# The first tile's key scores are read from the copy in SBUF instead of by way of DRAM

**Trace summary.** One profiled execution on the slowest core, in us unless ns is written; L12 is line 12 of the kernel. 1 busy time (PEld: TensorE's weight loads), 2 busy tenths in 40 slices (PEclk: granted clock), 3 DMA queues, 4 the chain that ended last, 5 costly groups with the idle time before them and its releaser, 6 DMA issues.

```text
span 3523.5 us, 25260 instructions
## 1 busy us (share of the span) xinstructions
PE 2820.5 (80%) x7958; PEld 1430.2 (41%) x7958; DVE 2299.5 (65%) x5613; ACT 557.5 (16%) x1113; POOL 1439.8 (41%) x1120
## 2 busy tenths in 40 slices
PE   8999999966768777788888877777777777777777
PEld 6777877622333333333333333333223322223232
DVE  1464153545539776666777788777777777777775
ACT  3332322201001110111111111111111111111110
POOL 3334422332225343444444444444444444444442
PEclk9999999987889998999998999999999999999999
DMA  4223313597678999999999999999999999999996
GB/s 166 77 96 118 127 66 135 195 402 282 273 311 364 420 421 420 403 376 399 384 381 371 408 416 420 421 421 421 420 421 420 421 421 420 421 421 421 419 415 251
DMA packets 194134, 1194.87 MB, mean 339 GB/s; under 512 B 20680, under 2 KB 38352, under 8 KB 60752
## 3 DMA queue, kind: packets, MB, share of 16 engines
q0 software_dynamic: 147456, 1073.81, 73.9%
q1 hardware_dynamic: 46544, 119.45, 9.3%
HBM read 1172.19 MB, written 20.98 MB: 339 GB/s over the span
## 4 chain that ended last, share of the span: by engine, by line
DMA 43%; PE 37%; DVE 15%; issue 4%; ACT 1%; POOL 0%; SPq 0%; DVEq 0%; ACTq 0%
DMA rows<-in_experts,index 34%; PE banks L882 18%; DMA scores<-key_scores 6%; PE banks L651 5%; PE banks L708 4%; PE banks L709 4%; PE banks L710 4%; DVE rows L1361 3%; DMA key_scores<-scores_out 3%; DVE diag L1338 1%; DVE ind L1162 1%; DVE ind L1155 1%; DVE rest L1156 1%; DVE val L1159 1%; PE banks L664 1%
## 5 line engine op out<-in xcount | busy, mean ns | idle before, releaser
L882 PE MATMUL banks<-rows,diag 128*128 128x512 f32 x4096 | 1946.3, 628 | 658.6 <-DVE diag L1338 658.5
L603 POOL DMA_INDIRECT rows<-in_experts,index x1024 | 1214.9, 1186 | 1589.5 <-PE banks L882 1471.6
L882 PEld LDWEIGHTS banks<-rows,diag 128*128 128x128 f32 x4096 | 794.1, 200 | 1794.3 <-DVE diag L1338 923.0
L1361 DVE CUSTOM_DVE_ANT_0 rows<-rows,hcur 128x1024 f32<-128x1024 f32 x1024 | 1224.5, 1224 | 399.2 <-DMA rows<-in_experts,index 370.5
L1064 ACT ACTIVATE gelu<-dots 128x2 f32<-128x2 f32 x512 | 101.9, 203 | 2241.2 <-DVE dots L1361 2241.1
L584 POOL TENSOR_TENSOR w_low<-stage,w_high 128x1024 fp32r<-128x1024 f32 x92 | 224.7, 2443 | 446.9 <-ACT w_high L941 446.9
L1338 DVE TENSOR_SCALAR diag<-params,gelu,gate 128x128 f32<-128x128 f32 x1024 | 308.4, 345 | 45.3 <-ACT gelu L1064 27.5
L1152 DVE MAX8 val<-scores 128x8 f32<-128x128 f32 x128 | 30.9, 283 | 345.3 <-DMA scores<-key_scores 345.2
L651 PE MATMUL banks<-h2T,wq 128*128 128x512 f32 x512 | 224.0, 592 | 0.0
L708 PE MATMUL banks<-hT_high,w_high 128*128 128x512 f32 x400 | 161.9, 405 | 0.3 <-PE banks L710 0.3
L709 PE MATMUL banks<-hT_low,w_high 128*128 128x512 f32 x400 | 158.4, 396 | 0.0
(11 more groups left out here) (157 smaller groups left out, 1955.6 us busy)
## 6 DMA issues: line engine op xcount, KB each, us to landing
stage<-in_weights SPq DMA_DIRECT2D x76, 512.0 KB, 3.3
wq<-in_w_query SPq DMA_DIRECT2D x16, 1024.0 KB, 19.0
rows<-in_experts,index POOLq DMA_INDIRECT x1024, 28.0
stage<-in_w_out SPq DMA_DIRECT2D x16, 512.0 KB, 3.7
key_scores<-scores_out SPq DMA_DIRECT2D x16, 512.0 KB, 14.5
scores<-key_scores SPq DMA_DIRECT2D x64, 128.0 KB, 7.3
x<-in_x SPq DMA_DIRECT2D x8, 512.0 KB, 6.8
guv<-in_x SPq DMA_DIRECT2D x8, 512.0 KB, 4.2
```

The source lines that it names most:

```text
L603: pool.indirect_dma_start(out=rows[:, s, :], out_offset=None, in_=experts_in, in_offset=bass.IndirectOffsetOnAxis(ap=mem.index[:, i % INDE ...
L882: last = pe.matmul(y[i // PH % 2][:, c, :], mem.diag[:, n % DIAGS, :], rows[:, n % RING, D + c * GROUP:D + (c + 1) * GROUP], start=False, ...
L1361: last = dve.tensor_tensor_reduce(out=u, in0=u, in1=hcur[:, t % 2, :], scale=1.0, scalar=0.0, op0=ALU.mult, op1=ALU.add, accum_out=mem.dot ...
```

**Old kernel.**

- median of 3 runs: 3526.94 us
- the profiled execution, its own time: 3525.56 us
- its span in the trace: 3523.5 us
- TensorE busy: 2820.5 us (80%)
- VectorE busy: 2299.5 us (65%)
- GpSimd busy: 1439.8 us (41%)
- ScalarE busy: 557.5 us (16%)
- DMA, mean over the span: 339 GB/s
- mean granted TensorE clock: 0.937 of full speed

**Task.**

```python
SEQ, D_MODEL = 1024, 1024
PEER_HEADS, PEER_NKEYS, PEER_TOPK = 8, 128, 16

def peer_ffn(x, w_q, keys_1, keys_2, u_tab, v_tab):
    q = (x @ w_q).reshape(B, S, PEER_HEADS, PEER_KEY_DIM)
    s1 = jnp.einsum('bshd,nd->bshn', q[..., :PEER_HALF], keys_1)
    s2 = jnp.einsum('bshd,nd->bshn', q[..., PEER_HALF:], keys_2)
    v1, i1 = lax.top_k(s1, PEER_TOPK)
    v2, i2 = lax.top_k(s2, PEER_TOPK)
    # sums of all pairs, the 16 best of them, softmax over these 16
    ...
    ue = u_tab[idx]
    act = jax.nn.gelu(jnp.einsum('thkd,td->thk', ue, x)) * gate
    ve = v_tab[idx]
    return jnp.einsum('thk,thkd->td', act, ve)
```

**Change tried.** In the first half (heads 0 to 7 of tiles 0 to 3) tile 0's scores are no longer stored to DRAM or loaded back. `best_of_sets` of units 0 to 7 reads tile 0's part of `key_scores` once ScalarE has copied it. ScalarE's next copy into that buffer now also waits until VectorE has read the tile's scores, besides the store. The loads begin with unit 8, and their counts are shifted to fit; the second half is as it was.

```diff
             def store_scores(n):
                 sp.wait_ge(match_taken, n + 1)
-                sp.dma_start(scores_out[n].rearrange("t p c -> p t c"), key_scores).then_inc(scores_stored, 16)
+                first = 1 if n < PH else 0
+                sp.dma_start(scores_out[n, first:].rearrange("t p c -> p t c"), key_scores[:, first:, :]).then_inc(scores_stored, 16)
 
             def load_scores(i):
...
                 sp.wait_ge(scores_stored, 16 * (head + 1))
-                if i >= 2:
-                    sp.wait_ge(scores_free, i - 1)
+                sp.wait_ge(scores_free, i - 1)
...
                     if last and s == 2:
-                        load_scores(0)
...
                     if last and s == 5:
-                        load_scores(1)
...
-                if i + LEAD < UNITS:
+                if PH <= i + LEAD < UNITS:
                     load_scores(i + LEAD)
...
                 act.wait_ge(match_done, head + 1)
                 if head > 0:
                     act.wait_ge(scores_stored, 16 * head)
+                    act.wait_ge(scores_free, min(head, PH))
                 act.activation(key_scores, match, ACT.Copy).then_inc(match_taken, 1)
...
             def best_of_sets(i):
-                dve.wait_ge(scores_in[i % 2], 16 * (i // 2 + 1))
-                top_of([mem.scores[:, i % 2, c, :] for c in range(2)], [mem.rest[:, c, :] for c in range(2)],
+                if i < PH:
+                    dve.wait_ge(match_taken, i + 1)
+                    sets = [key_scores[:, 0, c * NKEYS:(c + 1) * NKEYS] for c in range(2)]
+                else:
+                    dve.wait_ge(scores_in[i % 2], 16 * ((i - PH) // 2 + 1))
+                    sets = [mem.scores[:, i % 2, c, :] for c in range(2)]
+                top_of(sets, [mem.rest[:, c, :] for c in range(2)],
                        [mem.val[:, c, :] for c in range(2)], [mem.ind[:, c, :] for c in range(2)], 2)
                 dve.sem_inc(scores_free, 1)
```

**Forecast.** The prediction took gather bytes at 420 GB/s as the limit once the 65 us loop was cut: ceiling 103 us, less some 15 us for the queue, about 87 us gained; likeliest 3440 us, range 3424 to 3468.

**Effect.** The edit saved 2.9% of the run time.

The changed kernel takes 3425.47 us (median of 4 runs, 3422.65 to 3427.41) against 3527.2 us for the kernel before in the same set of runs (median of 4), a ratio of 0.9711 with a 95% interval of 0.9698 to 0.9725: 101.7 us less. The two profiled executions, 3525.56 and 3427.39 us, are 98 us apart.

The account below looks back on a forecast made before the run.

Parts of the forecast that it names:

- The loop: First tile's units: TensorE's products and query, match, ScalarE's copy, two serial transfers, then VectorE's maxima; 65 us a unit.
- 136 us on the chain: Units 2 to 7: both transfers leave the loop, six times 22.6 us, leaving 42.4 us a unit; not all expected.
- A part of the loss was given back before: Before the change, VectorE, busy 63.2 of 65 us, already catches up part of the slow units' loss; not won twice.
- The rate behind 1131 us: After 1131 us the DMA rate is 420 GB/s and nothing there changes.
- TensorE as a second limit: First tile's units: TensorE is busy 46 us each, so a unit will hardly be shorter than about 45 us.
- 15 us taken off for a queue that runs dry: With 16 row slots and none freed during 13.73 us of query, the queue won't stay full: some 15 us off.
- the ceiling worked out from the bytes: 741 to 1131 us: 122.4 MB at 420 GB/s take 291 of 390 us; with bytes left out, at most 103 us gained.
- Bytes: About 4 us gained for the 1.6 MB no longer stored and loaded.
- The other side: Freed time goes to colliding queries, weight loads and gathers, and ScalarE's new wait delays copies: some 3540 us; slower had chance 0.01.

**Why the prediction was right in its mechanism and its gain 15 us too small.**

The prediction was 3440 us, within 3424 to 3468; measured were 3425.47 us, inside the range but close to its low end. The gain forecast was 87 us, the gain measured 101.7.

**The main cause.** In the first tile's units VectorE waited for two transfers in series, the store of the scores to DRAM (14.78 us) and the load back (7.81), although the scores lay in SBUF. While it waited TensorE ran out of row products and no row slot came free, so the gathers ran dry: from 741 to 1066 us DMA moved 301 GB/s, where it moves 421 in the same units after the change. With the wait gone and every transfer kept the kernel took 3430.94 us, 96 of the 101.7 us. With the wait for the store put back and no byte added it took 3465.21 us, 39.7 us more than the changed kernel.

**The loop.** It was said that a unit is a closed loop of 65 us through TensorE's query, the match, the copy, two transfers and VectorE. That held: with 12 us of each query taken out of the kernel before (seven of the product's eight terms), a unit fell from 64.7 to 53.3 us and the kernel to 3465.4 from 3524.61 us; the same cut in the changed kernel was worth 0.9 us.

**136 us on the chain, not all to be won.** Right, and the limit that cut it was the one named. With the load and the store out, the chain is left with 42.4 us a unit; the changed kernel has 43.2. From 741 us on, 122.5 MB had to be moved, which took 390 us and now takes 292, at 421 GB/s, and the rest of the kernel is 2389 us before and after.

**A part of the loss was given back before.** This held too. Six loops shorter by 21.5 us (64.7 to 43.2) would be 129 us, 27 more than were won. In the 65 us from 1066 us on, the kernel before did 32 rows, two units, for which the changed kernel at 43.2 us a unit needs 86 us: 21 of the 27 us. The bytes count this by themselves, as they cover the whole stretch.

**The rate behind 1131 us.** The prediction took it as 420 GB/s; it is 406 on average, with slices of 371 to 403 GB/s between about 1410 and 1940 us. Nothing hung on it, as that part takes 2389 us in both kernels.

**TensorE as a second limit.** A unit was said to be hardly shorter than about 45 us, since TensorE is busy 46 us in it. That was a little too high, as the 46 us hold some time at a lower clock. Back to back the work is 13.73 us of query, 27.5 of row products (four times 6.87) and 1.8 of match, 43.0 us; the unit came to 43.2 us. In the kernel before TensorE stood idle for 18 to 20 us in each unit, and the granted clock fell to 0.50, the lower of its two levels (1.2 GHz). One such place in its timeline, and two stretches there (the clock is the third number from the right):

```profile
841.51 10.46 PE L882 MATMUL banks<-rows,diag 128*128 128x512 f32 x24
871.11 13.11 PE L882 MATMUL banks<-rows,diag 128*128 128x512 f32 x24 [19.13 <-DVE diag L1338]
...
857.00:869.00 12.00, 0.00 (x0) 0.00 (x0) 3.33 (x17) 0.00 (x0) 0.00 (x0) 0.50 0.84 352
869.00:875.00 6.00, 3.90 (x5) 1.82 (x6) 5.64 (x17) 0.20 (x1) 0.00 (x0) 0.50 0.01 1
```

The 24 matmuls of row products behind the standstill took 13.11 us and the same number before it, at full clock, 10.46. These 2.65 us a unit are nearly all of the difference between 45.8 us, TensorE's busy time from 806 to 871 us, and 43.0. With the wait the standstill is gone, and the clock is 1.00 from 843 to 916 us. So TensorE is as close to being the limit as can be, busy 222.6 of 227 us after the change, but it does not bound: freed of 72 us of its work it gave 0.9 us, while 6.3 MB more of transfers cost 15.8 us, their time at 421 GB/s (15). That an engine is 98% busy did not make it the limit.

**The step that failed: 15 us taken off for a queue that runs dry.** The prediction argued that TensorE frees no row slot in 13.73 us of query, so that the DMA queue would not stay full, and took 15 us off the gain for it. The term measured nothing: the rate is 421 GB/s from 741 to 1033 us, the queries included. The idle gap that the kernel before had in each query, 829 to 837 us in one unit, was itself a result of the loop: at the end of the wait for the scores no gather was under way any more, later ones landed as early as 5.4 us after their issue, and in the query the queue was dry again. In the changed kernel gathers stand in line all the time. Their time from issue to landing, over two stretches, is told by these lines, first of the kernel before (871 to 936 us), then of the changed one (806 to 936 us):

```profile
DMA to landing us min/median/max: 5.4/9.9/16.7
```

```profile
DMA to landing us min/median/max: 18.1/27.1/33.3
```

18.1 us at the least is more than the 13.7 us of the query, so the queue lasts through it. The fear was not far off, though: with ten slots instead of sixteen the queue did dry up at the end of each query and the kernel took 3442.26 us, 16.8 us more. Without the 15 us, the ceiling worked out from the bytes (99 us of slack and 4 us for the bytes left out, 103 us) was the forecast to give: 3424 us against 3425.47. That the ceiling could be reached rested on two things which the prediction did not have: sixteen slots outlast a query, and TensorE's work at full clock is 43.0 us a unit and not 46.

**Bytes.** 4 us were counted for 1.6 MB left out in that stretch; with all 2.1 MB of the eight units put back the kernel took 5.5 us more, and 2.1 MB at 421 GB/s are 5 us.

**The rate.** 421 GB/s is the rate of the changed stretch, and 420 or 421 that of most slices behind it in both profiles. The Trainium skill, "HBM Reference", section "Specifications (TRN2)", gives about 358 GB/s as a core's share of its HBM domain and about 425 GB/s for a core that streams alone, bounded by its 16 DMA engines. This case's trace agrees with the second, 421 GB/s on one core at work. As an estimate by the first figure of this page of the Trainium skill, 122.4 MB would take 342 us and the gain would stop at about 48 us; the measured rate rules that out.

**The other side.** The forecast's rival, that freed time would be lost to colliding queries, weight loads and gathers, about 3540 us, did not happen: the weight load of 1 MB took 16.7 us at the median instead of 19.0 (all sixteen loads), and ScalarE's copies waited for TensorE's match and not for VectorE.

**What to carry to other kernels.**

Where a chain holds 23 us of waiting per unit, work out two gains: the wait times its count, and the bytes of the stretch at the rate that the saturated stretches show. The smaller one is the forecast, as long as no engine's own work in a unit, taken at the full clock, is longer than what is left; here the bytes gave it to within 2 us with nothing taken off. Idle gaps of the DMA queue seen in the kernel before don't carry over when they are themselves made by the wait that is removed: compare the gap with the time from issue to landing in a stretch where the queue is full. Where a chain waits for data that an engine has just written to SBUF, read them there, even if other parts must go through DRAM: here the wait cost 96 us and the bytes 5 or 6.

**What was not expected of the hardware.**

TensorE at 98% busy and a DMA share of 1.02 at 421 GB/s ran side by side for 227 us, and the query took 13.73 us there as it did in the kernel before. The mean granted clock of TensorE was 0.84 of full speed in the slow units, where TensorE stood idle for some 19 us in each, and 0.98 in the same units after the change. The query took 13.73 us in both, as the clock was back at 1.00 by then (819 to 833 us); only the row products straight behind the standstill paid, 2.65 us a unit. No run tests this part by itself.

A store to DRAM of 512 KB took 14.1 to 15.1 us beside gathers (median 14.8) and one of 384 KB 11.9 to 12.8 us (median 12.1): three quarters of the bytes took 0.82 of the time.
